# Mixing stage of a hybrid encoder step: another order of units, gate products, outputs and states

**Trace summary.** How to read it: one execution, slowest core, us unless ns; L and a number is a source line. 1 busy time by engine, 2 the same in 40 slices (tenths; PEclk the granted TensorE clock), 3 DMA queues, 4 the chain that set the end, 5 groups by cost and what they waited for, 6 DMA issues and landing times. The chain is left out here.

```text
span 795.6 us, 13364 instructions; the slowest of 8 cores (786.6 to 795.6 us)
## 1 busy us (share of the span) xinstructions
PE 764.5 (96%) x5164; PEld 688.5 (87%) x5164; DVE 422.5 (53%) x861; ACT 341.5 (43%) x694; POOL 131.2 (16%) x205
## 2 busy tenths in 40 slices
PE   6989899999999999999999998898899999999998
PEld 3876578889898988989898997896799999999998
DVE  4556263465446473727465483563446766663441
ACT  4544443434334343534344346253445655553331
POOL 0002021322222232222222223232100000000000
PEclk8989899999999999999999999788889999999999
DMA  8674841504020303020200347200064545555660
GB/s 239 187 210 138 248 158 49 171 8 159 25 83 13 94 1 106 2 83 25 79 2 1 112 152 253 107 1 2 27 222 159 203 164 208 164 202 172 209 194 15
DMA packets 34815, 92.46 MB, mean 116 GB/s; under 512 B 3296, under 2 KB 19552, under 8 KB 29760
## 3 DMA queue, kind: packets, MB, share of 16 engines
q1 hardware_dynamic: 34752, 91.61, 36.0%
HBM read 83.59 MB, written 8.01 MB: 115 GB/s over the span
## 5 line engine op out<-in xcount | busy, mean ns | idle before, releaser
L1036 PE MATMUL p_psP<-p_whi,p_xhi 128*128 128x512 f32 (+1 forms) x352 | 143.2, 407 | 4.3 <-ACT p_ob L563 3.8
L1036 PE MATMUL p_psP<-p_whi,p_xlo 128*128 128x512 f32 (+1 forms) x352 | 139.9, 397 | 0.0
L1036 PE MATMUL p_psP<-p_wlo,p_xhi 128*128 128x512 f32 (+1 forms) x352 | 139.3, 396 | 0.0
L92 ACT ACTIVATE r_whi<-r_wst 128x1024 fp32r<-128x1024 f32 x72 | 73.9, 1049 | 46.9 <-DMA r_wst<-in_w_ff 46.9
L1033 PE MATMUL p_psP<-p_xhi,p_whi 128*128 128x256 f32 (+1 forms) x288 | 85.5, 297 | 3.2 <-DVE p_ob L731 3.2
L99 DVE TENSOR_TENSOR r_wlo<-r_wst,r_whi 128x1024 fp32r<-128x1024 f32 x72 | 85.7, 1218 | 0.0
L1033 PE MATMUL p_psP<-p_xhi,p_wlo 128*128 128x256 f32 (+1 forms) x288 | 83.3, 289 | 0.0
L1033 PE MATMUL p_psP<-p_xlo,p_whi 128*128 128x256 f32 (+1 forms) x288 | 82.9, 288 | 0.0
L1036 PEld LDWEIGHTS p_psP<-p_whi,p_xhi 128*128 128x128 f32 (+1 forms) x352 | 64.5, 183 | 20.7 <-ACT p_ob L563 4.2
L1036 PEld LDWEIGHTS p_psP<-p_whi,p_xlo 128*128 128x128 f32 (+1 forms) x352 | 64.1, 182 | 18.2
L1036 PEld LDWEIGHTS p_psP<-p_wlo,p_xhi 128*128 128x128 f32 (+1 forms) x352 | 64.5, 183 | 16.2
(11 more groups left out here) (256 smaller groups left out, 1618.5 us busy)
## 6 DMA issues: line engine op xcount, KB each, us to landing
r_wst<-in_w_ff SPq DMA_DIRECT2D x36, 1024.0 KB, 5.1
p_wst<-in_w_in SPq DMA_DIRECT2D x32, 512.0 KB, 9.9
p_nat<-in_np SPq DMA_DIRECT2D x14, 512.0 KB, 3.8
p_xst<-in_xp SPq DMA_DIRECT2D x14, 512.0 KB, 5.7
e_bias<-in_bias SPq DMA_DIRECT2D x2, 1280.0 KB, 11.5
scratch_b<-p_ob SPq DMA_DIRECT2D x6, 256.0 KB, 2.1
e_kvB<-scratch_b SPq DMA_DIRECT2D x1, 1536.0 KB, 8.5
p_xst<-in_x SPq DMA_DIRECT2D x4, 288.0 KB, 8.8
```

The lines of the kernel that those rows point to most:

```text
L92: self.nc.scalar.activation(self.whi[z][:, e, :, :], self.wst[z][:, e, :, :], ACT.Copy).then_inc(self.whi_ready, 1)
L1036: last = nc.tensor.matmul(ps[0:r, :], xa[b % 2][:, kk, t * P:t * P + r], wa[z][:, kk, :], **args)
```

**Old kernel.**

| | before |
|---|---|
| median of 2 runs | 797.81 us |
| profiled execution, its own time | 797.58 us |
| profiled execution, span of its slowest core (core 7) | 795.6 us |
| spans of the 8 cores | 786.6 to 795.6 us |
| TensorE busy over the span | 764.5 us, 96% |
| VectorE busy | 422.5 us, 53% |
| ScalarE busy | 341.5 us, 43% |
| GpSimd busy | 131.2 us, 16% |

**Task.**

```python
def stick_breaking_block(q, k, v, q_pos, k_pos):          # group A; here the sample frames
    z = jnp.einsum('bqhd,bkhd->bhqk', q, k).astype(jnp.float32) / math.sqrt(D_HEAD)
    mask = k_pos[None, :] < q_pos[:, None]
    log_1m = jnp.where(mask, -jax.nn.softplus(z), 0.0)
    later = lax.cumsum(log_1m, axis=3, reverse=True) - log_1m
    w = jnp.where(mask, jnp.exp(jax.nn.log_sigmoid(z) + later), 0.0)
    return jnp.einsum('bhqk,bkhd->bqhd', w.astype(v.dtype), v)

def chunk_band_prompt(q, k, v, table):                    # group B: softmax over own and 8 earlier chunks
    ...
    s = s + rel_bias(table, dist)[None, None]
    s = jnp.where(valid[None, :, None, None, :], s, NEG_BIG)
    p = jax.nn.softmax(s, axis=-1)
    o = jnp.einsum('bchqk,bckhd->bcqhd', p.astype(v.dtype), vb)

def hgrn2_block(S, xs):                                   # group C
    q, k, v, log_f = xs
    G = jnp.cumsum(log_f, axis=1)
    ...
    A = jnp.einsum('bihk,bjhk,bijhk->bhij', q, k, decay)
    o = jnp.einsum('bhij,bjhv->bihv', A, v) + jnp.einsum('bihk,bhkv->bihv', q * jnp.exp(G), S)
    k_dec = k * jnp.exp(G_last[:, None] - G)
    S_new = jnp.exp(G_last)[..., None] * S + jnp.einsum('bjhk,bjhv->bhkv', k_dec, v)

oc = rmsnorm(oc, onorm_c).reshape(B, T, W_C) * jax.nn.silu(gc)
```

**Change tried.** SA and SB become units 0 and 1 and the bands follow. The product of queries and gates and the eight levels of gate totals are computed by VectorE ahead of the turns, and VectorE also multiplies the keys, which GpSimd did. The recurrent outputs come in turns 9 to 11, in the order of tiles 0, 2, 1, and their squares, scaling and gating follow in the turns. TensorE takes the sample's tile last in a level. The turned keys and the states stay behind the turns, after the outputs.

```diff
-    SA, SB = NBAND, NBAND + 1
-    NUNIT = NBAND + 2
+    SA, SB, FIRST = 0, 1, 2
+    NUNIT = FIRST + len(bands)
+    OUT = (0, 2, 1)
...
     @block.gpsimd
-        nc.gpsimd.tensor_tensor(qp[:, :, :], q[:, :, :], f[:, :, :], ALU.mult).then_inc(qp_begun, 1)
-                kv, right = halves(k, i)[:, ..., 0:m], totals(i)[:, ..., 1:2]
-                nc.gpsimd.tensor_tensor(kv, kv, right.to_broadcast(list(kv.shape)), ALU.mult).then_inc(ks_ready, 1)
...
     @block.scalar
+            n = turn - LEVELS
+            if 0 <= n < 3:
+                sum_squares(n)
+            if 0 <= n - 1 < 3:
+                scale(n - 1)
         for t in range(3):
             act.wait_ge(khT_ready, t + 1)
             nc.scalar.activation(khn[0:r, t, :], turned_keys(t)[0:r, :], ACT.Copy).then_inc(khn_ready, 1)
...
     @block.vector
         def merge(i):
...
+            kv = halves(k, i)[:, ..., 0:m]
+            nc.vector.tensor_tensor(kv, kv, z[:, ..., 1:2].to_broadcast(list(kv.shape)), ALU.mult).then_inc(ks_ready, 1)
+        dve.wait_ge(loaded["c"], 32)
+        dve.wait_ge(loaded["f"], 16)
+        nc.vector.tensor_tensor(qp[:, :, :], q[:, :, :], f[:, :, :], ALU.mult).then_inc(qp_begun, 1)
+        for i in range(1, LEVELS):
+            total(i)
         for turn in range(TURNS):
+            j = turn - 3
+            if j in (SB, FIRST + H - 1, NUNIT - 1):
+                evacuate(j)
...
+            if 0 <= turn - LEVELS < 2 * ring.early:
+                ring.split_dve(dve, turn - LEVELS)
+            if 0 <= turn - LEVELS - 1 < 3:
+                gate(turn - LEVELS - 1)
...
-        gate(0)
         new_states(0)
-        gate(1)
         new_states(1)
-        gate(2)
...
     @block.tensor
+        def outputs(n):
+            t = OUT[n]
...
-                    for t in tiles_at(i):
+                    for t in tiles_at(i)[::-1]:
+                        if t == 2 and i:
+                            pe.wait_ge(taken_s, i)
...
+            if 0 <= turn - LEVELS < 3:
+                outputs(turn - LEVELS)
             j = turn - 2
```

More of the change, by code:

```diff
@@ L423, in _ @@
                 sp.wait_ge(unit_done, NU)
-                sp.dma_start(early["rf"][:, :, :], scratch["c"][1].rearrange("h p t -> p h t")).then_inc(loaded["c"], 16)
+                sp.dma_start(early["rf"][:, :, :], scratch["c"][1].rearrange("h p t -> p h t")).then_inc(loaded["f"], 16)
                 for t in range(2):
@@ L1093, in mix @@
     bands = [(t, h) for t in range(2) for h in range(H)]
-    NBAND = len(bands)
-    SA, SB = NBAND, NBAND + 1
-    NUNIT = NBAND + 2
-    width = lambda j: BW if j < NBAND else SK
-    b_no = {j: i for i, j in enumerate([z for z in range(NUNIT) if z != SA])}
+    SA, SB, FIRST = 0, 1, 2
+    NUNIT = FIRST + len(bands)
+    width = lambda j: BW if j >= FIRST else SK
     LEVELS = 9
     tiles_at = lambda i: (2, 0, 1) if i <= 5 else (0, 1)
+    OUT = (0, 2, 1)
     r_of = lambda t: NEW if t == 2 else P
@@ L1159, in _ @@
         nc.gpsimd.memset(cps[:, SK:SK + 1], 1.0).then_inc(init, 1)
-        pool.wait_ge(loaded["c"], 48)
-        nc.gpsimd.tensor_tensor(qp[:, :, :], q[:, :, :], f[:, :, :], ALU.mult).then_inc(qp_begun, 1)
[L1162 to L1175, removed]
-                kv, right = halves(k, i)[:, ..., 0:m], totals(i)[:, ..., 1:2]
-                nc.gpsimd.tensor_tensor(kv, kv, right.to_broadcast(list(kv.shape)), ALU.mult).then_inc(ks_ready, 1)
-        for t in range(3):
+        pool.wait_ge(init, 5)
+        pool.wait_ge(s_scanned, 1)
+        nc.gpsimd.tensor_tensor(wb[SA][:, 0:SK], cps[:, 1:SK + 1], cps[:, 0:SK], ALU.subtract).then_inc(w_ready, 1)
+        for n, t in enumerate(OUT):
             r = r_of(t)
-            pool.wait_ge(so_ready, t + 1)
+            pool.wait_ge(so_ready, n + 1)
             nc.gpsimd.tensor_scalar(rs[0:r, t, :], so[0:r, t, :], 1.0 / P, EPS, ALU.mult, ALU.add).then_inc(rsm_ready, 1)
-            pool.wait_ge(rsm_ready, t + 1)
+            pool.wait_ge(rsm_ready, n + 1)
             nc.gpsimd.tensor_tensor(rs[0:r, t, :], rs[0:r, t, :], mhalf[0:r, :], ALU.pow).then_inc(rs_ready, 1)
@@ L1186, in _, with sum_squares, scale @@
     def _(act):
+        def sum_squares(n):
+            t = OUT[n]
+            r = r_of(t)
+            act.wait_ge(o_done, n + 1)
+            for h in range(H):
+                last = nc.scalar.activation(on[t][0:r, h * P:(h + 1) * P], psA[t][0:r, h, :], ACT.Square, accum_out=so[0:r, t, h:h + 1])
+            last.then_inc(so_ready, 1)
+        def scale(n):
+            t = OUT[n]
+            r = r_of(t)
+            act.wait_ge(rs_ready, n + 1)
+            for h in range(H):
+                last = nc.scalar.activation(on[t][0:r, h * P:(h + 1) * P], psA[t][0:r, h, :], ACT.Copy,
+                                            scale=rs[0:r, t, h:h + 1])
+            last.then_inc(osc_ready, 1)
         for turn in range(TURNS):
@@ L1190, in _ @@
                 act.wait_ge(z_ready, j + 1)
-                act.wait_ge(e_ready, SA - 1)
                 nc.scalar.activation(ub[j % 2][:, 0:SK], psZ[:, 0:SK], ACT.Sigmoid, scale=-float(DH) ** -0.5
@@ L1194, in _ @@
             elif j < NUNIT:
-                act.wait_ge(nmax_ready, b_no[j] + 1)
+                act.wait_ge(nmax_ready, j)
                 if j >= 2:
                     act.wait_ge(wT_ready, j - 1)
-                d = den[:, bands[j][0], bands[j][1]:bands[j][1] + 1] if j < NBAND else den_s[:, :]
+                t, h = bands[j - FIRST] if j >= FIRST else (0, 0)
+                d = den[:, t, h:h + 1] if j >= FIRST else den_s[:, :]
                 w = width(j)
@@ L1207, in _ @@
                 last = nc.scalar.activation(wT[j % 2][:, 0:4, :], psW[:, 0:4, :], ACT.Copy)
-                r = P if j < NBAND else NEW
+                r = P if j >= FIRST else NEW
                 nc.scalar.activation(wT[j % 2][0:r, 4, :], psW[0:r, 4, :], ACT.Copy).then_inc(wT_out, 1)
@@ L1219, in _ @@
             nc.scalar.activation(khn[0:r, t, :], turned_keys(t)[0:r, :], ACT.Copy).then_inc(khn_ready, 1)
[L1221 to L1240, removed]
     @block.vector
     def _(dve):
-        dve.wait_ge(loaded["bias0"], 16)
         dve.wait_ge(loaded["k"], 48)
@@ L1251, in merge @@
             if i == 1:
-                dve.wait_ge(qp_begun, 1)
+                dve.wait_ge(tot_ready, 8)
             else:
-                dve.wait_ge(tot_ready, i - 1)
                 dve.wait_ge(qp_ready, i - 1)
@@ L1257, in merge, with total @@
             nc.vector.tensor_tensor(qv, qv, z[:, ..., 0:1].to_broadcast(list(qv.shape)), ALU.mult).then_inc(qp_ready, 1)
+            if i >= 2:
+                dve.wait_ge(ks_ready, i - 1)
+            kv = halves(k, i)[:, ..., 0:m]
+            nc.vector.tensor_tensor(kv, kv, z[:, ..., 1:2].to_broadcast(list(kv.shape)), ALU.mult).then_inc(ks_ready, 1)
+        def total(i):
+            z = totals(i)
+            if i >= 2:
+                dve.wait_ge(tot_ready, i - 1)
             if i <= 5:
@@ L1283, in take, with evacuate, gate @@
             last.then_inc(taken, 1)
+        def evacuate(j):
+            dve.wait_ge(av_done, j + 1)
+            if j >= FIRST:
+                t = bands[j - FIRST][0]
+                nc.vector.reciprocal(rden[:, t, :], den[:, t, :]).then_inc(recip, 1)
+                dve.wait_ge(recip, 2 + t)
+                dst = mixed[t][:, WH:2 * WH].rearrange("p (h d) -> p h d", d=DH)
+                nc.vector.tensor_tensor(dst, psO[:, t, :, :], rden[:, t, :].unsqueeze(2).to_broadcast([P, H, DH]),
+                                        ALU.mult).then_inc(o_out, 1)
+            else:
+                nc.vector.tensor_copy(mixed[2][0:NEW, 0:2 * WH].rearrange("p (a h d) -> p a h d", a=2, d=DH), psO[0:NEW, :, :, :]
+                                      ).then_inc(o_out, 1)
+        def gate(n):
+            t = OUT[n]
+            r = r_of(t)
+            dve.wait_ge(osc_ready, n + 1)
+            nc.vector.tensor_tensor(mixed[t][0:r, 2 * WH:D], on[t][0:r, :], g[0:r, t, :], ALU.mult).then_inc(mixed_c, 1)
+        dve.wait_ge(loaded["c"], 32)
[3 more added lines that the diff above has]
+            total(i)
         for turn in range(TURNS):
+            j = turn - 3
+            if j in (SB, FIRST + H - 1, NUNIT - 1):
+                evacuate(j)
             j = turn
@@ L1291, in _ @@
                 dve.wait_ge(s_masked, 1)
+                dve.wait_ge(init, 5)
                 nc.vector.tensor_tensor_scan(out=cps[:, 0:SK][:, ::-1], data0=ub[j % 2][:, 0:SK][:, ::-1],
@@ L1296, in _ @@
                 dve.wait_ge(z_ready, j + 1)
-                if j < NBAND and bands[j] == (1, 0):
+                if j == FIRST:
+                    dve.wait_ge(loaded["bias0"], 16)
+                    dve.wait_ge(s_scanned, 1)
+                if j == FIRST + H:
                     dve.wait_ge(loaded["bias1"], 16)
[L1299 to L1302, removed]
+                if j > FIRST:
+                    dve.wait_ge(e_ready, j - 2)
                 w = width(j)
```

(77 more changed lines are left out.)

**Predicted.** TensorE, with both its neighbours, was taken to pace each turn between projection and feed-forward. The old 797.8 us plus 1.5 us delay at the last level minus 11.1 us in the tail gave 788.2; predicted 788 us, range 782 to 795.

**Outcome.** Change in run time: -0.78%.

The kernel became faster by less than 1%: the ratio of after to before is 0.9922, with a 95% interval of 0.9901 to 0.9944. On the 797.81 us of before that is 6.2 us, a time of about 791.6 us; the medians of all runs are 800.28 us before and 795.98 us after. The forecast was 788 us, a gain of 9.8 us. The profiled execution took 800.41 us, its slowest core 798.4 us, which is longer than the 21 runs behind the ratio (787.8 to 798.6 us). It shows clearly what happened, since its cores fall into two groups.

A forecast was written before the change was run, and what follows sets the result against it.

The forecast's parts named there:

- The step that missed: Recurrence levels: the stretch at the slow clock, a level of 4.22 us against 2.35, keeps its old length.
- the up-front gate products: Ahead of level 1: gate products computed before the turns delay that level by some 1.4 us.
- The tail: Last recurrence level's end to the next stage: 23.2 us after the change, 11.1 us less than the old 34.3.
- The end of the outputs: After the last level: 1.6 us for turn 8's remainder, then turns of 4.1, 4.2 and 2.7 us.
- the chain behind them: End of the tail: last output through squares, root, scaling, turned-key copies, state products and states, 10.6 us.
- Ahead of the last level: Early turns up to the last recurrence level: a net delay of 1.5 us at that level.
- the value products: Turns 2 and 3: the sample units' value products cost about 3.8 us more than band units there.
- idle gaps: Early turns: idle gaps take in about half of the delay from value products and gate products.
- The gain reaches the end: Feed-forward behind the mixing stage: TensorE-bound, so the gain should reach the end.
- a total of 2.21 us beside GpSimd: VectorE's first gate total: 2.21 us beside GpSimd, should be under 1 us alone.
- the rival: All eight levels: VectorE's added products outlast TensorE's work, clock stays low, about 812 us; no separate chance given.

**Why the prediction came out near, and where a step of it missed.**

**The main cause of the outcome.** The new order shortens the mixing stage by about 10 us on most cores, from a median of 80.4 us over eight cores to 70 us on six of them. On two of eight the TensorE clock fell to the 1.2 GHz level for 30.5 us at a wait of 2.5 us ahead of level 1 of the recurrence, their stages took 81.6 and 81.7 us, and the slowest of eight cores sets the time. What reached the end is 6.2 us (ratio 0.9922). In the 21 runs that enter the ratio the median core's span averages 785.0 us and the slowest core's 791.8 us; in the profile before they were 791.5 and 795.6. In the profile the two cores with the long stretch were granted 0.965 and 0.959 of the clock, the others 0.980 and more. In six of the 21 runs the slowest core was granted 0.966 to 0.968, and they took 793.5 to 798.4 us; in one it was granted 0.985, and the run took 787.8 us; in the other fourteen it was granted 0.970 to 0.981, and they took 788.8 to 798.6 us. With the gate totals computed in the turns again, which all but removes the wait, the slowest of four cores on another chip took 11.6 us less than the old kernel there. So the slow-clock stretch on single cores is the cause found for what is missing from the gain; that it is all of it is not shown.

**The step that missed** is the clock. The prediction saw that the old kernel ran part of the levels at the low clock and kept that stretch "at its old length". The old kernel had one of 13.5 to 17.3 us ahead of the last level on seven of eight cores and of 3.5 us on the eighth, behind a wait of 2.1 us; the changed one has over 30 us on two cores, 3.3 to 3.5 us on three, and no fall behind the wait on the three cores where the wait was only 0.9 to 1.0 us. The prediction had priced the up-front gate products at 1.4 us of delay and not asked what TensorE does meanwhile. VectorE now does 4.0 us of products and totals before the scan and the masked copies that level 1 needs, and TensorE stands idle ahead of it.

With that wait filled by matmuls no core's clock fell before the last level; with the totals computed in the turns again the wait was 0.63 us, no clock fell behind it either, and all eight stages took 66.9 to 68.8 us. With the wait made 4.9 to 6.5 us the clock fell on all eight cores. Over all traces of both kernels and the variants, a wait of 2.1 us or more ahead of a level was followed by the low clock every time, on 39 cores of 39, at the latest 2.7 us after its end; behind a longest wait of 0.6 to 1.0 us it never was, on 17 of 17. So that the wait costs the clock is shown.

What sets the length stays open. That the sample units' value products hold a fallen clock down, which was my theory, is not borne out: with 32 of the 40 left out and the long wait in place, stretches still reached 30.8 us. In the changed kernel the two cores with the long stretch lost the clock 0.7 us before the wait's end, the three with a short one 1.7 to 2.4 us after it. And in each stretch behind such a wait, in every kernel, the clock rose within 2 us of the start of the last matmul of some band's scores, the first band's on one core and the fourth's on another. Neither was tested by a run.

The Trainium skill, "TensorE: Matmul & The Clock Gate", Part 1, says that the throttled clock is the default and that activity releases it, and that 4/8 and 8/8 are the two states one sees. The trace agrees with the two in the mixing stage, 0.50 and 1.00 in the stretches read; how soon work released the throttle differed from core to core, from 3.3 us to three whole stretches of 10 us at 0.50 to 0.53 with TensorE busy throughout.

**The tail**, from the last level to the feed-forward, was forecast to lose 11.1 us and lost 7.9 (from 35.5 to 27.6 us, from the start of the last level). From that level's end on I had 23.2 us; on the profiled core it is 26.4 (549.95 to 576.30). The end of the outputs came after 14.1 us instead of 12.6, with a wait of 1.02 us for a copy in it, and the chain behind them took 12.3 us instead of 10.6: TensorE waits 3.35 us for the turned keys' copies, and the clock falls there again, so the state products take 3.43 us where they took 2.05. With the outputs put behind the turns alone the stretch is about 30 us, so 2 to 3 us of the gain are the outputs' place among the turns. The larger part, 5 to 6 us, is left for the sample units' leaving the tail, which was not undone alone. The clock has a share in both that was not separated: on the profiled core the old tail ran at 0.50 from 549.1 to 562.5 us, the new one from 569.3 to 572.6 and just before its end.

**Ahead of the last level** a delay of 1.5 us was forecast. The terms given for it, 3.8 us for the value products and 1.4 us for the gate products with half taken in by idle gaps, make 2.6. Level 1 alone began 2.2 us later and not 1.4 (7.1 us into the stage instead of 4.9, on core 0). Still six cores reached the last level after 41.3 to 42.6 us where the eight of before took 41.1 to 46.9, mostly since the stretch at the low clock was shorter: the one old core with a short stretch took 41.1 us, so at a like clock the new order is 0.2 to 1.5 us later. Two cores took 54.2 and 54.3.

**Partly luck.** On six cores the stage came out near the forecast (80.4 + 1.5 - 11.1 = 70.8 us, measured 69.0 to 70.2) since two misses cancel: the tail lost 3.2 us less, and what lies ahead of it became 3 us shorter, by a clock that the forecast had left alone, and not 1.5 us longer.

**The gain reaches the end**, but not whole: the feed-forward went from 219.9 to 220.2 us to 220.3 to 222.1 us, up to 2 us more. It begins at the low clock in both kernels: on the core profiled before from 576.4 to 583.1 us, on the one after from 576.1 to 586.3. **VectorE** did as forecast: a total of 2.21 us beside GpSimd took 0.76 us alone. The Trainium skill, "SBUF — State Buffer", section "SBUF: two separate sides", has the two engines share a port pair under an exclusive lock; the two durations agree with it, and so does the end of the slow total at 505.89 us, 0.6 us after GpSimd's product of 503.05 to 505.28. And **the rival**, that VectorE's added products outlast TensorE's other work and every turn idles at the low clock, did not occur: these products, 0.75 us a level, never held up TensorE once the turns ran; the low clock came from a single wait ahead of them.

**What to carry to other kernels.**

When work is pulled ahead of a loop, ask what the matmul engine does meanwhile: 2.7 us of totals, moved to where TensorE had nothing else, cost two cores of eight some 12 us each, and back in the turns they cost nothing. On eight cores look at all the clocks and not at the median: the old kernel's stretches already ranged from 3.5 to 17.3 us over its cores, so a single core's was no length to carry over, and the slowest of eight pays for the longest. And price a wait on TensorE by the matmuls behind it at half the clock, not by its own length alone.

**What the runs showed of the hardware.**

A busy TensorE does not always get its clock back soon. Behind waits of 2.1 to 6.5 us it stayed at 1.2 GHz for 3.3 to 30.8 us although the engine worked on without a pause; in the changed kernel, behind the same wait of 2.5 us, it was 3.3 to 3.5 us on three cores and over 30 us on two. Waits of 0.6 to 1.0 us in the same place left it at 2.4 GHz. Filling a wait of 2.5 us with matmuls that nobody reads kept the clock at 2.4 GHz through the levels on all eight cores.
